# Hybrid attention and convolution block: the second gate's weights move behind w_gu, w_gu comes in four parts

**Trace summary.** The page is one execution under the profiler, slowest core; times in us unless marked ns, Lnnn a source line. Parts: engine busy times, 40 slices in busy tenths (PEclk is TensorE's granted clock), DMA queues, the critical chain, the costliest instruction groups (busy, mean ns, idle before and its releaser), DMA issues.

```text
span 251.4 us, 2813 instructions; the slowest of 8 cores (246.7 to 251.4 us)
## 1 busy us (share of the span) xinstructions
PE 209.1 (83%) x952; PEld 165.8 (66%) x952; DVE 175.7 (70%) x304; ACT 119.7 (48%) x192; POOL 7.9 (3%) x13
## 2 busy tenths in 40 slices
PE   5059999789889889935769993999699999999960
PEld 1059689779887744513458882787588888888830
DVE  0079904436294799979986752999499997979932
ACT  2472340247732010138197624771587757866611
POOL 2000020000000000000000000000000000003300
PEclk9999999999998888875667887688778888888995
DMA  5999999999999999999999999999999999996002
GB/s 123 297 328 320 312 336 351 325 326 334 321 329 338 318 329 330 336 336 322 315 355 317 334 337 328 347 340 334 334 344 331 342 325 327 336 328 204 0 0 85
DMA packets 14466, 75.24 MB, mean 299 GB/s; under 512 B 1746, under 2 KB 1778, under 8 KB 11764
## 3 DMA queue, kind: packets, MB, share of 16 engines
q1 hardware_dynamic: 14256, 74.77, 90.1%
q10 hardware_dynamic: 196, 0.30, 0.4%
HBM read 74.54 MB, written 0.52 MB: 299 GB/s over the span
## 4 chain that ended last, share of the span: by engine, by line
PE 44%; DMA 23%; DVE 17%; ACT 8%; issue 2%; DVEq 2%; ACTq 1%; SPq 1%
PE ps L975 20%; DMA ring<-w_gu 12%; PE ps L981 10%; DMA ring<-w_mod 8%; DVE ring L587 5%; PE ps L898 5%; DMA x<-xs 3%; PE ps L842 2%; DVE ring L605 2%; DVE wlo L738 2%; ACT whi L486 2%; PE ps L838 1%; ACT s L408 1%; DVE top L637 1%; PE ps L914 1%
## 5 line engine op out<-in xcount | busy, mean ns | idle before, releaser
L738 DVE TENSOR_TENSOR wlo<-ring,whi 128x1024 fp32r<-128x1024 f32 (+1 forms) x66 | 78.0, 1227 | 18.4 <-ACT whi L486 15.4
L486 ACT ACTIVATE whi<-ring 128x1024 fp32r<-128x1024 f32 (+1 forms) x66 | 65.3, 1040 | 33.9 <-DMA ring<-w_gu 26.7
L975 PE MATMUL ps<-whi,h 128*128 128x512 f32 x176 | 57.8, 469 | 13.1 <-ACT whi L486 10.2
L975 PEld LDWEIGHTS ps<-whi,h 128*128 128x128 f32 x176 | 40.1, 235 | 23.6 <-DVE h L731 8.2
L587 DVE SCALAR_TENSOR_TENSOR ring<-ring,condb 128x1024 f32<-128x1024 f32 x32 | 37.5, 1220 | 9.7 <-DMA ring<-w_mod 9.6
L981 PE MATMUL ps<-wlo,h 128*128 128x512 f32 x88 | 30.2, 452 | 0.0
L975 PE MATMUL ps<-whi,act 128*128 128x512 f32 x84 | 25.3, 426 | 0.0
L898 PEld LDWEIGHTS ps<-hT,ring 128*128 128x128 f32 x192 | 23.2, 201 | 2.6 <-DVE conv L665 1.6
L898 PE MATMUL ps<-hT,ring 128*128 128x130 f32 (+1 forms) x192 | 23.7, 287 | 1.3 <-DVE conv L665 1.3
L981 PEld LDWEIGHTS ps<-wlo,h 128*128 128x128 f32 x88 | 20.0, 228 | 4.7 <-DVE wlo L738 0.5
L975 PEld LDWEIGHTS ps<-whi,act 128*128 128x128 f32 x84 | 17.6, 212 | 3.5
(11 more groups left out here) (125 smaller groups left out, 220.4 us busy)
## 6 DMA issues: line engine op xcount, KB each, us to landing
ring<-w_mod SPq DMA_DIRECT2D x32, 512.0 KB, 16.6
ring<-w_gu SPq DMA_DIRECT2D x7, 2048.0 KB, 30.8
ring<-w_down SPq DMA_DIRECT2D x20, 512.0 KB, 18.1
ring<-w_gate SPq DMA_DIRECT2D x16, 512.0 KB, 25.3
ring<-w_conv SPq DMA_DIRECT2D x3, 2048.0 KB, 30.5
ring<-w_gu SPq DMA_DIRECT2D x6, 1024.0 KB, 20.1
ring<-w_out SPq DMA_DIRECT2D x2, 2048.0 KB, 26.4
ring<-w_q SPq DMA_DIRECT2D x1, 2048.0 KB, 27.0
```

The source lines that it names most:

```text
L486: a.activation(whi[:, p % HIGHS, 0:tiles, :].rearrange("p k n -> p (k n)"), slot(chunk)[:, first * HALF:(first + tiles) * HALF], ACT.Copy) ...
L738: v.tensor_tensor(wlo[:, p % LOWS, 0:tiles, :].rearrange("p k n -> p (k n)"), slot(chunk)[:, first * HALF:(first + tiles) * HALF], whi[:, ...
L975: pe.matmul(ps[:, bank, :], lhs[:, m, first_tile + q, :], whi[:, p % HIGHS, q, :], start=start and q == 0 and m == 0, stop=False)
```

**Old kernel.**

- time, median of 3 runs: 252.8 us (252.56 to 253.09)
- time of the profiled execution: 253.22 us
- its span, slowest core (all 8 cores): 251.4 us (246.7 to 251.4)
- busy: PE, PEld, DVE, ACT: 209.1, 165.8, 175.7, 119.7 us
- HBM read: 74.54 MB, 299 GB/s over the span
- granted TensorE clock, dies 0 and 1: 0.843 and 0.912

**Task.**

```python
mod = (silu(c) @ w_ada + b_ada)[:, None, :]
sh1, sc1, g1, sh2, sc2, g2 = jnp.split(mod, 6, axis=-1)
h = rmsnorm(x, g_norm1) * (1.0 + sc1) + sh1
proj = h @ w_in                        # q, k, v, gate_b, gate_c, xc
attn = banded_sink_attention(q, k, v, sinks, rel_bias)
conv = gate_b * causal_short_conv(gate_c * xc, conv_w)
merged = jnp.concatenate([rmsnorm(attn, g_attn_out), rmsnorm(conv, g_conv_out)], axis=-1)
x = x + g1 * (merged @ w_out)          # the sum is called x1 in the kernel
h2 = rmsnorm(x, g_norm2) * (1.0 + sc2) + sh2
gate, up = jnp.split(h2 @ w_gu, 2, axis=-1)
x = x + g2 * ((silu(gate) * up) @ w_down)
return rmsnorm(x, g_final)             # D = 1024, FF = 2816, all float32
```

**Change tried.** The two chunks of the second gate now stand right after w_down 0 and w_down 1, and each of their four blocks is loaded just ahead of one w_down piece; VectorE does one gate dot ahead of each of those eight pieces' low parts. TensorE spreads the gate, and ScalarE copies it, among the w_down pieces. All w_gu chunks come as four transfers of 512 KB. On TensorE the attention half of the second output projection goes ahead of the convolution half of the first. On VectorE x1's second half goes ahead of two of the four dots of modulation pair 5, the other two go between the steps of x1's norm, and `low_h2(0)` goes ahead of the last dot of pair 6.

```diff
-GATE_AFTER = (3, 6)
+GATE_BESIDE = (0, 1)
...
-for _g in range(FG):
-    ORDER += [("gu", _g)] * (_g > 0) + [("gate", 2 + half) for half in range(2) if GATE_AFTER[half] == _g]
-ORDER += [("wd", n) for n in range(6)]
+ORDER += [("gu", _g) for _g in range(1, FG)]
+for _n in range(6):
+    ORDER += [("wd", _n)] + [("gate", 2 + half) for half in range(2) if GATE_BESIDE[half] == _n]
...
-                       (("gu", 0), 4), (("gu", 1), 2), (("gu", FG - 2), 2), (("gu", FG - 1), 2)):
+                       *((("gu", n), PG) for n in range(FG))):
...
                     for part, w in enumerate(tiles):
+                        if which[0] in GATE_BESIDE:
+                            load(n + 1, block_of(w_gate[ORDER[n + 1][1]], part, D, 1), D, part, part * D)
                         load(n, block_of(w_down, half * FC + first + at, HALF, w), w * HALF, part, at * HALF)
...
             for p in range(DOWN_FIRST + 4, len(PIECES)):
                 high(p)
+                if p - MOD_BLOCKS - 1 in GATE_PIECES:
+                    half = GATE_PIECES.index(p - MOD_BLOCKS - 1)
+                    make_gate(1, half, B_G2[half])
...
-            for half in range(2):
+
+            def make_x1(half):
...
-                if half == 0:
-                    make_pair(1, 1)
+
+            make_x1(0)
+            dot(PAIRS + 1, 0)
+            dot(PAIRS + 1, 1)
+            make_x1(1)
             v.wait_ge(S["x1_squared"], 1)
             v.tensor_scalar(mean4[:, 1:2], sumsq[:, 2:3], 4.0 / D, 4 * EPS, ALU.mult, ALU.add).then_inc(S["mean_made"], 1)
+            dot(PAIRS + 1, 2)
             v.drain()
             v.wait_ge(S["x1_squared"], 2)
             inv_sqrt(2, inv[:, 2:3], sumsq[:, 3:4], D, mean4[:, 1:2], S["x1_inv"])
+            dot(PAIRS + 1, 3)
+            finish_pair(1, 1)
...
-            make_pair(1, 2)
+            for b in range(MOD_BLOCKS - 1):
+                dot(PAIRS + 2, b)
             low_h2(0)
+            dot(PAIRS + 2, MOD_BLOCKS - 1)
+            finish_pair(1, 2)
...
+            def low_down(p):
+
+                for half in range(2):
+                    b = p - GATE_PIECES[half]
+                    if 0 <= b < MOD_BLOCKS:
+                        dot_gate(2 + half, b)
+                        if b == MOD_BLOCKS - 1:
+                            finish_gate(2 + half)
+                low(p)
...
             project(0, 0, AC)
+            project(1, 0, AC)
             pe.wait_ge(S["m_conv_made"], 1)
             project(0, AC, KC).then_inc(S["out_done"], 1)
-            project(1, 0, AC)
             spread_gate(1, B_G1[1])
             project(1, AC, KC).then_inc(S["out_done"], 1)
...
             for n, (half, first, tiles) in enumerate(DOWN_PIECES):
                 if n == 1:
                     turn_hidden(FG - 1)
+                if DOWN_FIRST + n - MOD_BLOCKS in GATE_PIECES:
+                    late = GATE_PIECES.index(DOWN_FIRST + n - MOD_BLOCKS)
+                    spread_gate(2 + late, B_G2[late])
```

More of the change, by code:

```diff
@@ L91 @@
 WD_CHUNKS[-1] = (*WD_CHUNKS[-1][:2], (2, 1, 1, 1, 1))
+PT = 2
+PG = KC // PT
 PARTS = [1] * N_CHUNKS
 for _chunk, _parts in (*((("mod", i), MOD_BLOCKS) for i in range(2 * PAIRS)), *((("gate", j), MOD_BLOCKS) for j in range(len(GATES))),
-                       (("gu", 0), 4), (("gu", 1), 2), (("gu", FG - 2), 2), (("gu", FG - 1), 2)):
+                       *((("gu", n), PG) for n in range(FG))):
     PARTS[AT[_chunk]] = _parts
@@ L98 @@
     PARTS[AT["wd", _n]] = len(_tiles)
-PT = 2
-PG = KC // PT
 PLAIN = 2
@@ L114 @@
 DOWN_HALF = sum(piece[0] == 0 for piece in DOWN_PIECES)
+GATE_PIECES = [next(_p for _p in range(DOWN_FIRST, len(PIECES)) if PIECES[_p][0] == AT["wd", _n]) for _n in GATE_BESIDE]
 X2_EARLY = DOWN_FIRST + DOWN_HALF
@@ L280, in _ @@
                 if kind == "gate":
+                    if which[0] >= 2:
+                        continue
                     src = w_gate[which[0]]
@@ L284, in _ @@
                     at = 0
+                    if which[0] in GATE_BESIDE:
+                        wait_slot(n + 1)
                     for part, w in enumerate(tiles):
+                        if which[0] in GATE_BESIDE:
+                            load(n + 1, block_of(w_gate[ORDER[n + 1][1]], part, D, 1), D, part, part * D)
                         load(n, block_of(w_down, half * FC + first + at, HALF, w), w * HALF, part, at * HALF)
@@ L515, in _ @@
                     act_high(n - 2)
-                if n - 4 in GATE_AFTER:
-                    half = GATE_AFTER.index(n - 4)
-                    make_gate(1, half, B_G2[half])
             high(DOWN_FIRST)
@@ L768, in _ @@
                     act_low(n - 2)
[L769 to L777, removed]
+            def low_down(p):
[6 more added lines that the diff above has]
+                low(p)
+            low_down(DOWN_FIRST)
             hidden(FG - 1)
-            low(DOWN_FIRST + 1)
+            low_down(DOWN_FIRST + 1)
             act_low(FG - 2)
-            low(DOWN_FIRST + 2)
+            low_down(DOWN_FIRST + 2)
             act_low(FG - 1)
@@ L798, in _ @@
             for p in range(DOWN_FIRST + 3, len(PIECES)):
-                low(p)
+                low_down(p)
                 if p == X2_EARLY + LOWS - 1:
@@ L1005, in _ @@
                     turn_hidden(n - 1)
-                if n - 3 in GATE_AFTER:
-                    half = GATE_AFTER.index(n - 3)
-                    spread_gate(2 + half, B_G2[half])
             def low_down(n):
```

**Effect.** Change in run time: -0.74%.

The changed kernel took 251.03 us (250.63 to 254.41, 5 runs) against 252.8 us (252.56 to 253.71, 5 runs), a ratio of 0.9926 with a 95% interval of 0.9902 to 0.995. It is 0.7% faster, a quarter of the 6.8 us that were forecast, and outside the range. The granted clock in the last 50 us is not the same on all cores and chips, and each kernel's time moves with it: on two other chips the kernel before also ran at about 248 us in some executions, which none of the five here did.

What follows compares the result with a forecast made beforehand. DMA was taken as full until about 230 us, with TensorE some 13 us behind and setting the end; minus 5.8, minus 3, plus 2.5, minus 0.5 gave 6.8 us off, so 246.0 us, range 243.8 to 249.5.

Steps and rivals of the forecast that it cites:

- The gain in the w_gu stretch: w_gu stretch: gates behind the last w_gu chunk remove 5.8 us of idle TensorE; no waits for whole 2 MB parts, perhaps 3 us.
- The cost on VectorE: First eight w_down pieces: dot plus low part takes 2.45 us against TensorE's 1.57; 7 us, of which 2 to 3 remain.
- lead of three pieces: Start of w_down: VectorE is three pieces (4.7 us) ahead, which hides most of its 7 us.
- the sum for TensorE's end: TensorE's end: minus 5.8, minus 3, plus 2.5, minus 0.5, that is 6.8 us off.
- The new orders: Around x1 and h2: they save little, 0.5 us, since the last modulation chunk sets that end.
- The strongest other side: w_down: VectorE falls behind without its lead, late ring slots stall DMA, 254.5 us; slower by over 0.2% had chance 0.05.

**Why the prediction was wrong.**

**What bounds the kernel.** The prediction took DMA to be full until 230 us and TensorE to be behind it by some 13 us, so that TensorE's end sets the time. That held on the slowest core. DMA still delivers its last bytes near 230 us after the change, and the slowest core's last matmul moved from 243.1 to 240.5 us, as the spans did, 251.4 to 248.8.

**The gain in the w_gu stretch had the right size and the wrong cause.** Moving the gate chunks behind w_gu was to take away 5.8 us of idle TensorE, and up to 9.3 us with w_gu in transfers of 512 KB and the new orders of the output projection, x1 and h2. The first w_down matmul of the slowest core came 8.5 us earlier, at 200.3 and not 208.8 us. But with the gate chunks back in their old place, and only the four parts and the new orders kept, TensorE was busy 60.0 of the 60 us from 140 to 200 on every core, where the slowest core of the kernel before has 53.7. So finer transfers, with the new orders, remove that idle time by themselves. Nor was there enough of it: 5.8 and 3 us were booked for the two, and the slowest core idled 6.3 us in that stretch. What the place of the gate chunks adds to them is the time of the two gate spreads, the eight small matmuls each that copy a half of the gate to all partitions, about 1.1 us each on TensorE: they left the w_gu stretch and came back in w_down, and the prediction priced neither side. That the size came out is in part luck too: on a second chip core 1 started w_down at 203.4 and not 205.7 us, 2.3 us earlier and not 8.5. Moving the chunks alone, with transfers of 2 MB, was not measured.

**The cost on VectorE was mis-sized, and this is the main cause.** The eight gate dots beside w_down were priced at 7 us, of which a lead of three pieces was to hide all but 2 to 3. Between the first w_down matmul and TensorE's end the slowest core took 40.2 us in place of 34.3, so 5.9 us of the 8.5 were given back. With the eight dots cut to 64 of 1024 columns and all else kept, the kernel took 247.67 us where the whole change took 253.43 on the same chip: the dots cost 5.8 us there, with the clock at 1.00 in w_down. A core took 38.7 us from the first w_down matmul to TensorE's end with them, 32.7 with the dots cut, and 30.8 in the kernel before, and the other 1.9 are near the length of the two spreads. At the clock 0.81 of the slowest core no run cut the dots with w_down starting near 200 us. An estimate there takes the 2.2 us of the spreads off the 5.9 and leaves 3.7 for the dots, where 2.5 was forecast. In the sum for TensorE's end, minus 9.3 plus 2.5 was forecast, and minus 8.5 plus 5.9 was measured.

**Why nothing hid them.** There were two errors in one step, the lead and the time to catch up. The lead of three pieces is not there. VectorE has one low part of w_down made and then waits for the last product of w_gu, in the timeline of the changed kernel's slowest core (start, duration, engine, line, operation, idle before it):

```profile
197.36 1.22 DVE L754 TENSOR_TENSOR wlo<-ring,whi 128x1024 fp32r<-128x1024 f32 x1
...
200.71 0.42 DVE L774 TENSOR_TENSOR hid<-ps,hid 128x256 f32<-128x256 f32 x1 [2.13 <-ACT hid L502]
201.06 1.22 DVE L613 SCALAR_TENSOR_TENSOR ring<-ring,condb 128x1024 f32<-128x1024 f32 x1
202.20 1.22 DVE L754 TENSOR_TENSOR wlo<-ring,whi 128x1024 fp32r<-128x1024 f32 x1
...
206.08 0.34 PEld L1003 LDWEIGHTS ps<-wlo,act 128*128 128x128 f32 x2 [0.52 <-DVE wlo L754]
...
207.81 1.36 PE L854 MATMUL ps<-ident,gate 128*128 128x128 f32 x8 [0.91 <-DVE gate L621]
```

TensorE starts w_down at 200.3 us with one low part ready. The profile page's totals hide that: VectorE's 70% of the span said nothing of these 40 us. A dot and a low part take VectorE 2.28 us back to back, TensorE's 6 matmuls take 1.57 us at the clock 0.81, and over eight pieces the difference is 5.7 us (an estimate), near the 5.9 that were lost. At 0.81 the chain of work that ended last is VectorE's until 217 us and TensorE's from there to the end, so TensorE had no slack left to make the loss good.

Nor does it help to spread the dots out, where the clock is 1.00. Against TensorE's 1.57 us a piece at 0.81, or 1.36 us at 1.00, a low part of 1.14 us leaves VectorE 0.43 or 0.22 us, over the 21 pieces' worth of w_down 9.0 or 4.6 us. The eight dots take 9.1 us, beside the other work of VectorE there. With the eight dots spread over 16 pieces, nothing left out, the kernel took 253.32 us, the same as with them beside the first eight (253.43); VectorE was busy 29.8 of 30 us between 205 and 235, and no core had the clock 0.81 there. At 0.81 the room is 9.0 us, and no run shows whether thinned dots would cost less. The prediction compared rates over eight pieces at 0.81, and should also have added up VectorE's work over all of w_down, at both clocks.

**The clock decides how much is left.** The prediction took 0.81 for all of w_down. The traces hold three cases, each row one core (the clocks are means of 140 to 200 and 205 to 225 us):

| clock in w_gu, in w_down | kernel | first w_down matmul, us | TensorE's end, us | between, us |
|---|---|---|---|---|
| 0.78, 0.81 | before | 208.8 | 243.1 | 34.3 |
| 0.81, 0.81 | changed | 200.3 | 240.5 | 40.2 |
| 0.79, 1.00 | before, second chip | 205.7 | 236.5 | 30.8 |
| 0.81, 1.00 | changed, second chip | 203.4 | 242.1 | 38.7 |
| 0.81, 1.00 | changed, narrowed dots, second chip | 203.5 | 236.2 | 32.7 |
| 0.89, 1.00 | before | 207.7 | 238.5 | 30.8 |
| 0.94, 1.00 | changed | 187.5 | 234.1 | 46.6 |

The clock 1.00 is the 2.4 GHz level; 0.81 lies between it and 1.2 GHz. Where the clock rises to 1.00 at the start of w_down, TensorE gets faster and VectorE does not, so before gains 3.5 us from it and the changed kernel 1.5. There the change loses 5.6 us on a core. Where the clock is about 1.00 all along, w_gu ends 20 us earlier than in the kernel before, and the end, at 234 us, waits for the last w_down transfers. On a chip whose slowest cores stay at 0.81 TensorE's end comes 2.6 us earlier; the profiled executions differ by as much, 253.22 to 250.63, and the medians by 1.8. On a second chip it took 253.4 us, about what before took in six of seven executions there.

**The new orders were priced at half a microsecond of gain.** No run shows a gain of theirs by itself, and in the traces they lose. With the old orders put back the first w_down matmul came at 199.0 to 202.8 us, and at 201.5 to 204.0 with the new ones and the dots cut to 64 columns, on one chip and on cores of the same clocks: some 2 us. TensorE now makes the first half of the output projection later, and VectorE waits for it. The changed kernel on the second chip, core 1:

```profile
106.38 0.69 DVE L727 TENSOR_TENSOR x<-ps,row 128x512 f32<-128x512 f32 x1 [1.63 <-PE ps L974]
...
111.65 0.69 DVE L727 TENSOR_TENSOR x<-ps,row 128x512 f32<-128x512 f32 x1 [1.52 <-PE ps L974]
```

The same two operations of before, the same core and chip, without a wait:

```profile
103.50 0.68 DVE L717 TENSOR_TENSOR x<-ps,row 128x512 f32<-128x512 f32 x1
...
110.04 0.69 DVE L717 TENSOR_TENSOR x<-ps,row 128x512 f32<-128x512 f32 x1
```

The last modulation dot, which h2 waits for, ended at 130.7 us and not at 126.8. The prediction had that dot bound by its transfer; in these traces VectorE runs back to back ahead of it. Whether the delay reaches the end is open: with narrowed dots and the old orders the kernel took 246.6 us on a third chip against 247.7 with the new orders on the second, and the clocks of the two differ.

**The strongest other side** had a ring slot released late and DMA stalled. DMA's share stayed at 1.00 between 200 and 225 us in the changed kernel. VectorE did fall behind, as that sentence said, but what it held up was TensorE.

**What to carry to other kernels.**

When work moves between two stretches, add up each engine's work over the whole stretch that receives it, at its back-to-back duration, and compare the sums, not the busy share of the span: here VectorE had 0.22 to 0.43 us to spare on each w_down piece and was given 9.1 us. When a change has two parts that aim at the same idle time, price it once: here the finer transfers, with the new orders, took all 6.3 us of it, and nothing was left for the gate chunks to gain. A lead that the buffers would allow exists only if the program order of the engine lets it be built; look in the timeline at what is ready when the stretch begins. And an engine that is second by a few per cent becomes the first when TensorE's clock rises, so a change should be priced at both clocks that the traces show.

**What the runs showed of the hardware.**

The granted clock differed between cores of one die, often by pairs, and not only between dies. In the kernel before on the second chip cores 4 and 5 had 0.81 in the window 205 to 225 us and the other six had 1.00; in the changed kernel on the first chip cores 2, 3, 6 and 7 had 0.81, cores 0, 4 and 5 had 1.00 and core 1 had 0.83. The Trainium skill, page "TensorE: Matmul & The Clock Gate", section "Seeing it yourself", tells of a current limiter that takes the whole die to 13/16 of full speed, which is 0.81, and holds it while the load lasts. The level agrees with these rows. The whole die does not: neighbours on a die held 0.81 and 1.00 at once, and the clock rose to 1.00 near 205 us on most cores of the second chip while TensorE stayed busy 30 of 30 us. These measurements decide. Which executions get the early rise was not settled; in the kernel before it is worth about 5 us, 248 against 253.

GpSimd's add of two tiles of 128 x 512 took 2.2 us in most traces. In the changed kernel on the second chip it took 6.7 us on seven cores and 5.6 on the eighth (and with the old orders put back, on another chip, 4.5 to 6.8 on six cores), while VectorE made low parts back to back, and ScalarE waited 4.6 us for it. With the eight dots thinned out VectorE was as busy and the add took 2.2 us, so the cause is open. Durations on GpSimd are rough in these profiles.
